# Heads of the recurrence stage unrolled on TensorE, key transposes on swapped banks, a smaller clear of the prefix-sum buffer

## The edit

On TensorE the loop over the heads becomes a Python loop, so that the head is written out 8 times, with constants in its waits. ScalarE, VectorE, GpSimd and the DMA queue keep their hardware loops. The four key transposes of a head alternate between banks 3 and 2, where they began with bank 2; the first then waits for the second copy of values out of its bank, where it waited for the third. Of `X` only the first column of each of the 18 tiles is cleared.

```diff
@@ keys_t, on TensorE
                     if k >= 2:
                         pe.wait_ge(kht_made, g * 4 + k - 1)
                     else:
-                        pe.wait_ge(v_made, g * 3 + 3)
+                        pe.wait_ge(v_made, g * 3 + 2 + k)
                     for d in range(2):
                         for i in range(2):
-                            ins = nc.tensor.transpose(PS[2 + k % 2][:, (2 * d + i) * P:(2 * d + i + 1) * P],
+                            ins = nc.tensor.transpose(PS[3 - k % 2][:, (2 * d + i) * P:(2 * d + i + 1) * P],
                                                       KH[:, k % 2, d, i, :], IDENT)
@@ the heads, on TensorE
-                with pe.Fori(0, NH) as g:
+                for g in range(NH):
@@ keys, on ScalarE
-                    nc.scalar.activation(KHT[:, k % 2].rearrange("p i n -> p (i n)"), PS[2 + k % 2][:],
+                    nc.scalar.activation(KHT[:, k % 2].rearrange("p i n -> p (i n)"), PS[3 - k % 2][:],
                                          ACT.Copy).then_inc(kht_made, 1)
@@ ahead of the heads, on GpSimd
-                nc.gpsimd.memset(X[:], 0.0).then_inc(x_zero, 1)
+                nc.gpsimd.memset(X[:, :, :, 0:1], 0.0).then_inc(x_zero, 1)
                 nc.gpsimd.memset(RM[:], 1.0).then_inc(x_set, 1)
```

## What the kernel has to compute

```python
h = rmsnorm(x, norm1) * (1.0 + sc1) + sh1
x_in, bg, cg, q, zf, zb, iv, og, ga, gb = split_proj(jnp.dot(h, w_in))
ya = jnp.dot(bg * short_conv(cg * x_in, conv_w, conv_b, row_w), w_out_a)
ob, S = hgrn2_branch(q, zf, zb, iv, og, lb, onorm, s0)
...
# in hgrn2_scan, by chunk
bcum = jnp.cumsum(lc, axis=1)
attn = jnp.einsum('btshk,bshk->bhts', qc[:, :, None] * decay, kc)
S_new = jnp.exp(blast)[..., None] * S + jnp.einsum(
    'bshk,bshv->bhkv', kc * jnp.exp(blast[:, None] - bcum), vc)
```

## Where the time went without the edit

| | |
|---|---|
| time, median of 3 | 2624.31 us (2623.44 to 2630.18) |
| the profiled execution | 2623.36 us, span 2621.6 us |
| busy in the span | TensorE 93%, VectorE 39%, ScalarE 32%, GpSimd 14% |
| first stage, 0 to 98 us | TensorE busy 81.65 of 98.00 us |
| last of the first stage and barrier, 98 to 116 us | TensorE busy 4.30 of 18.00 us, granted clock 0.73 |
| head 1, 116 to 267.86 us | TensorE busy 147.65 of 151.86 us, granted clock 0.99 |
| head 2, 267.86 to 417.78 us | TensorE busy 145.84 of 149.92 us, granted clock 1.00 |
| heads 3 to 8, to about 1315 us | TensorE busy 875.07 of 897.22 us, granted clock 1.00 |
| what follows, to 2621 us | TensorE busy 1175.72 of 1306.00 us, DMA share 0.66 |

### Profiler output for the unedited kernel

One profiled execution on the slowest core, in us unless ns is written; L12 is line 12 of the kernel. 1 busy time (PEld: TensorE's weight loads), 2 busy tenths in 40 slices (PEclk: granted clock), 3 DMA queues, 4 the chain that ended last, 5 costly groups with the idle time before them and its releaser, 6 DMA issues. The chain is left out here.

```text
span 2621.6 us, 47354 instructions
## 1 busy us (share of the span) xinstructions
PE 2430.2 (93%) x17645; PEld 2293.1 (87%) x17645; DVE 1024.7 (39%) x2630; ACT 841.9 (32%) x1989; POOL 368.8 (14%) x611
## 2 busy tenths in 40 slices
PE   7799999999999999999979989749999999999992
PEld 2399999999999999999979988549999999999992
DVE  2455364545446363545522434642122222222222
ACT  2454444444454444445422012101112111211112
POOL 0011110202111021111111114201010011101011
PEclk9899999999999999999989999879999999999996
DMA  7512112021211112121163433738887887788754
GB/s 268 173 43 62 51 51 62 27 80 35 77 35 55 59 43 72 30 77 43 60 217 101 133 104 121 264 106 267 292 265 242 275 292 253 239 290 283 242 187 161
DMA packets 368217, 376.22 MB, mean 144 GB/s; under 512 B 11803, under 2 KB 340539, under 8 KB 368096
## 3 DMA queue, kind: packets, MB, share of 16 engines
q1 hardware_dynamic: 353928, 326.58, 37.1%
q0 software_dynamic: 14160, 47.81, 6.6%
q10 hardware_dynamic: 10, 0.02, 0.0%
HBM read 330.82 MB, written 43.55 MB: 143 GB/s over the span
## 5 line engine op out<-in xcount | busy, mean ns | idle before, releaser
L717 PE MATMUL bank<-HT,W 128*128 128x384 f32 x5760 | 1049.3, 338 | 27.8 <-issue 15.7
L717 PEld LDWEIGHTS bank<-HT,W 128*128 128x128 f32 x5760 | 995.6, 188 | 33.1 <-issue 30.1
L2016 PE MATMUL bank<-XET,WEA 128*128 128x144 f32 x4096 | 510.9, 287 | 0.6 <-DVE XET L2088 0.6
L2016 PEld LDWEIGHTS bank<-XET,WEA 128*128 128x128 f32 x4096 | 505.5, 191 | 1.3 <-issue 0.7
L2031 PE MATMUL bank<-HID,WED 128*128 128x144 f32 x2048 | 257.8, 287 | 0.0
L2031 PEld LDWEIGHTS bank<-HID,WED 128*128 128x128 f32 x2048 | 252.6, 190 | 0.7
L1409 PE MATMUL bank<-YO,W 128*128 128x384 f32 x960 | 172.0, 336 | 18.5 <-ACT YO L1425 18.5
L1409 PEld LDWEIGHTS bank<-YO,W 128*128 128x128 f32 x960 | 168.3, 189 | 18.8 <-issue 18.8
L2047 ACT ACTIVATE SG<-bank 128x144 f32<-128x144 f32 x128 | 37.3, 291 | 409.5 <-PE bank L2016 409.5
L2117 DVE TENSOR_TENSOR GU<-SG,bank 128x144 f32<-128x144 f32 x128 | 38.9, 304 | 300.4 <-ACT SG L2051 300.4
L2055 ACT ACTIVATE YT<-bank 128x144 f32<-128x144 f32 x128 | 37.3, 291 | 274.3 <-PE bank L2031 274.3
(11 more groups left out here) (218 smaller groups left out, 2794.3 us busy)
## 6 DMA issues: line engine op xcount, KB each, us to landing
WEA<-in_w_e_gate_dram SPq DMA_DIRECT2D x64, 1024.0 KB, 4.8
WEA<-in_w_e_up_dram SPq DMA_DIRECT2D x64, 1024.0 KB, 10.5
WED<-in_w_e_down_dram SPq DMA_DIRECT2D x64, 1024.0 KB, 9.7
W_FULL<-in_w_in_dram SPq DMA_DIRECT2D x80, 512.0 KB, 3.7
AW<-in_w_ada_dram SPq DMA_DIRECT2D x10, 2048.0 KB, 9.0
sg_d<-QR SPq DMA_DIRECT2D x48, 192.0 KB, 1.9
GL<-sg_d POOLq DMA_DIRECT2D x48, 192.0 KB, 2.7
ya_d<-CY SPq DMA_DIRECT2D x24, 192.0 KB, 1.9
```

The source lines that it names most:

```text
L717: ins = nc.tensor.matmul(bank[:, 0:CH], W[:, slot, a, k, :], HT[:, b, k, at * CH:(at + 1) * CH], start=(i == 0 and k == 0), stop=(i == 2 a ...
L2016: ins = nc.tensor.matmul(PS[2 * s + f % 2][:, 0:NX], WEA[:, 4 * s + f // 2, k, (f % 2) * P:(f % 2 + 1) * P], XET[:, k, :], start=(k == 0), ...
```

## Timing with the edit

Faster: a run takes 1.4% less time than it did.

The changed kernel takes 2586.86 us (2584.84 to 2589.13, 4 runs) against 2623.88 us before (4 runs). The ratio is 0.9856, with a 95% interval of 0.9844 to 0.9867: 37 us less. The forecast was 2592 us.

What follows compares the result with a forecast made beforehand. TensorE was taken to bound the stage of the heads; removing its idle times, 15.7 + 14.7 + 1.9 = 32.3 us, with later stages only moving, gave 2592 us, between 2584 and 2605.

Steps and rivals of the forecast that it cites:

- TensorE sets the end of the stage: Stage of the heads: TensorE idles in two places only, so shortening its idle time there shortens the run one for one.
- The stages behind only moved: Stages behind the heads: separated by a barrier, they should only move.
- the jump at the loop's edge: Before a head's first product: seven gaps of 2.35 us with no releaser vanish without a branch, taking 15.7 us away.
- The wait for the values' copy: First key transpose, 8 heads: the 1.83 us wait goes, as the other bank needs only the second copy; 14.7 us.
- The clear: Start of the heads: clear falls from 2.03 to about 0.10 us, VectorE's clears bound next; about 1.9 us off.
- The strongest way to slower: Written-out heads: four instruction-fetch stalls of 2.25 us per head cost 72 us, giving 2664 us; chance of slower 0.03.
- The argument used for holding it unlikely: Heads' loop: its body already runs about 150 us from edge to edge, straight on, without a fetch gap.

## Review

### Why the prediction was right, and which terms were too small

The prediction added three idle times of TensorE that the change takes away, 15.7 + 14.7 + 1.9 = 32.3 us, and came to 2592 us. The kernel took 2586.86 us, 37 less than before. The mechanism was right, and two terms were sized too small: the jumps brought 19.1 us for the 15.7 forecast, and the wait for the values 15.9 for 14.7.

**TensorE sets the end of the stage, so its idle time comes off one for one.** It did. Its unbroken run through the heads in the trace after (145.4 us from head to head, all of it busy) shows that no wait took the place of the old ones. The stages behind only moved: from the first matmul of the merge to the end it took 1286.65 us before and 1286.61 after. Between the last transpose of head 8 and that matmul 0.66 us came back (18.77 us before, 19.43 after).

**The main cause: the jump at the loop's edge.** With the loop alone written out the kernel took 2604.98 us, ratio 0.9922 (0.9905 to 0.9938), about 20 of the 37 us. The prediction said 15.7, the sum of seven idle times in which TensorE has no named releaser. In the traces of the kernels before and after it is 19.1: the head-to-head distance was 150.13 us in the mean, and is 145.41, and 1.99 of the difference belongs to the wait for the values; 7 x 2.73 = 19.1. Two things were left out:

- The idle time isn't the distance. The last transpose of a head is shown with 0.27 us, but without a gap the next product starts 0.02 us after its start. From start to start the edge took 2.62 us where 2.35 were idle. Over seven edges that is 17.5 us.
- After one of the seven gaps the granted clock fell from 1.00 to 0.50 for some 3 us. That head was about 1.6 us longer, in busy time, so no list of waits has it. The two windows behind that gap and the one in which the clock recovers read, in the kernel before:

```profile
717.32:718.50 1.18, 1.18 (x4) 1.18 (x5) 0.00 (x0) 0.00 (x0) 0.00 (x0) 0.51 0.57 170
718.50:720.00 1.50, 1.50 (x6) 1.50 (x5) 0.00 (x0) 0.00 (x0) 0.00 (x0) 0.50 0.81 223
720.00:722.00 2.00, 2.00 (x11) 2.00 (x11) 0.00 (x0) 0.00 (x0) 0.00 (x0) 0.81 0.45 133
```

**What a jump costs.** With two heads in each round of the loop and waits against registers kept, gaps stood only at the three jumps, and heads behind no jump took the same 145.41 us as with constants. So it is the jump, not register arithmetic. Whether a jump costs anything hangs on the length of the body: with two experts in each round of the experts' loop, some 1,700 matmuls and weight loads in place of 850, the kernel took 2645.44 us, 58.6 more than the changed kernel, with 39.0 us of idle time at seven jumps and 70 instruction packets in place of 3. With the same work in the short body the 15 jumps have no gap at all, and the 3 packets all come in the first expert. Where there is a gap, an instruction packet starts 2.5 to 3.1 us ahead of the product that ends it, at each of 38 jumps in six traces, and the stage of the heads took 69 packets written out, 74 with three jumps and 86 with seven. A heads' loop with a body short enough to jump for free was not run; with a third of the products left out, a body of about 1,700 in place of 2,176, its seven gaps stayed, at 3.4 to 3.8 us. So for this loop it is the packets at the jump that show the refetch.

The Trainium skill has such a mechanism in "Runtime: NRT & Kernel Launch", section Instruction fetch mechanics: instructions are fetched ahead in sequence, and a taken branch whose target isn't in the current window of two pages "forces a DMA fetch of the target page before execution can continue". The packets here agree. The sizes there do not fit. The same section of the Trainium skill gives TensorE a buffer of 2048 instructions, in which a body of about 1,700 matmuls and weight loads could be held unless the waits and branches beside them bring it over. It also states that instructions come in blocks of 256; a window of two such pages would be, by an estimate from that figure, 512, too few for the short body of 850. But both loops of about 1,700 had a gap at each jump, and the one of 850 had none; the measurement decides.

**The wait for the values' copy.** The prediction took 8 x 1.83 = 14.7 us of idle time. From the start of the last values transposes to the first key transpose it took 2.32 us and takes 0.33: 8 x 1.99 = 15.9 us. It is the same slip as at the edge. With the swap alone the kernel took 2612.14 us, ratio 0.9945 (0.9928 to 0.9962), only 12.6 less. Its trace shows the wait gone in all heads, but the granted clock fell behind four of the loop's seven gaps, where it fell behind one before, at about 1.6 us each. So in this trace part of the swap's gain was lost at gaps that only the written-out loop takes away; why the clock falls behind some gaps and not behind others stays open.

**The clear.** The prediction said 1.9 us, by VectorE's own clears as the next bound; the first product indeed waits for those now. From the clear to the first product it took 2.88 us and takes 0.73, 2.15 us less. Only 1.86 of it is the clear's, as forecast: with the small clear alone it took 1.02 us. The other 0.29 goes with the loop, a term that the prediction put at nothing: from the end of the last clear to the first product it took 0.33 to 0.34 us in all five traces with the heads in a loop, and 0.05 to 0.06 in the three with the heads written out. In the changed kernel's trace 1.0 us came back, as the first 192 products ran longer at the low clock (36.40 us for 35.40). That isn't a price of the clear: with the small clear alone they took 35.21 us.

**The strongest way to slower**, stalls of the written-out program for its instructions, did not come: TensorE was busy for 1166.34 of 1166.34 us in the written-out heads, while 69 instruction packets were fetched. The argument used for holding it unlikely, that the body already ran 150 us without a gap, was the right one.

**The sum of the traces**: 19.1 (jumps) + 15.9 (values) + 2.15 (clear and the loop's entry) - 1.0 (low clock at the start) - 0.66 (ahead of the merge) = 35.5 us, and 1.3 more lie ahead of the clear, in the first stage, which the change doesn't touch. Between the traces of all these kernels the end of that stage moves by some 7 us, whichever part of the change they hold; what sets it stays open.

### What to carry to other kernels

Look for idle time of the bounding engine just behind a loop's jump with no releaser, and compare the count of instruction packets: a long body that is refetched shows there, and writing the whole loop out took the gaps away here. Cutting a body shorter helps only if it gets short enough: 850 matmuls and weight loads had no gap, and 1,700 still did. Writing out a short loop only in part can make it too long, and cost 58.6 us here. Size a gap from start to start against the same pair of instructions where there is no wait, not by the idle time in the row, and look at the granted clock behind it. A bank that was drained one step earlier is a free way to move a wait off the path, when nothing else depends on the order.

### What the runs showed of the hardware

- A TensorE loop whose body is short jumps back for free: 15 jumps of the experts' loop (a body of some 850 matmuls and weight loads) show no gap, with 3 instruction packets in all, and none after the first expert. With the body doubled, each jump costs 5.6 us of idle time and the packets are 70.
- The price of the jump differs with the place: 1.9 to 2.5 us idle in the heads' loop, where the DMA share within the gap was 0.00; 3.4 to 3.8 us with a third of the heads' products left out (0.35 in the gap); 5.6 us in the experts' loop, where the share was near 1 (1.09 just ahead of the first jump). From the start of its instruction packet to the first product it takes 2.5 to 3.1 us in all three; what grows is the time until that packet starts. That it queues behind other transfers fits this and was not tested by itself.
- An idle time of 2 us in TensorE sometimes brings the granted clock to 0.50 for some 3 us (one gap of seven before, four of seven with the swap alone, two of seven with the small clear alone, one of three with heads in pairs), and sometimes doesn't, with gaps of nearly the same length (2.20 us with and 2.35 us without, in one trace). It costs 1.5 to 1.6 us each time. Behind all seven gaps of 3.4 to 3.8 us and all seven of 5.6 us the clock fell.
- Entering the hardware loop goes with about 0.3 us more on TensorE: 0.33 to 0.34 us from the last clear to the first product in five traces with a loop, 0.05 to 0.06 in three without.
